# Self-attentions of a two-layer decoder trunk: the value products of a head pair placed directly behind a chunk of scores in TensorE's order, at five places

## The chip, the cores and the metric

The kernel runs on one core of one Trainium2 chip. The time is device time in microseconds (us) of the whole program, one execution, and the median over several executions. TensorE is the matrix engine (PE in the profile; PEld are its weight loads), VectorE is DVE, ScalarE is ACT, GpSimd is POOL, SyncE is SP and issues most of the DMAs. Each engine works through its own queue of instructions in the order in which the program lists them, and waits on semaphores (counters) that other engines raise.

## The reference

The input is 512 tokens of width 1024, float32, and a memory of 256 tokens. Two layers follow each other, each with a self-attention mixer, a cross-attention to the memory and a SwiGLU block. Only the self-attentions matter here:

```python
# layer 0: 8 heads of 64, causal; three dilated windows over the same scores,
# merged by their softmax denominators (the kernel folds them into one mask, m0)
q = partial_rope(heads(q), cos, sin)
k = partial_rope(heads(k), cos, sin)
att = dilated_attention(q, k, heads(v)).transpose(0, 2, 1, 3).reshape(Bsz, L, B_WIDTH)
return jnp.concatenate([rec, att], axis=-1) @ w_out      # rec: the recurrent branch
# layer 1: 16 query heads of 64 over 2 key heads, window of 128 keys, a sink per head
s = jnp.einsum('bhgnqd,bhnkd->bhgnqk', qb, kband).astype(jnp.float32) * (hd ** -0.5)
s = jnp.where(mask, s, NEG)
p = e / den
o = jnp.einsum('bhgnqk,bhnkd->bhgnqd', p.astype(v.dtype), vband)
return o.transpose(0, 2, 1, 3).reshape(Bsz, L, C_Q_WIDTH) @ w_out + b_out
```

## The kernel before

**The work.** Activations lie feature-major in SBUF (1024 features as 8 tiles of 128 partitions, 512 tokens along the free dimension). Every float32 weight is split into a high and a low part, and each product of two matrices is made of three TensorE matmuls: high by high, high by low, low by high (helper `product`, lines 777, 780 and 781, 512 columns each). Weights arrive over SP's queue in units of 512 KB; POOL makes the high part `w_hi` (line 704), DVE the low part `w_lo` (line 1422).

**A self-attention, head pair by head pair.** Heads are taken in pairs (p), since a head is 64 wide and two of them fill 128 partitions. For each pair five things happen, in this order:

1. *Scores* (TensorE, `mixer_scores` line 1112, `window_scores` line 1223): query block by keys, contraction over 64 rows, so the array is used as a tile of 64 by 128, written in the profile as 64*128. The scores of a pair are cut into chunks of query blocks: three in layer 0 (`mixer_plan`: blocks 0 and 1, block 2, block 3), two in layer 1 (`window_plan`).
2. *Maxima* (DVE, lines 1749 and 1850): mask, row maxima, result to `prob_mixer` or `prob_window` in SBUF.
3. *Exponentials* (ACT, lines 2414 and 2482), then reciprocals of the sums (DVE, lines 1757 and 1860), then the normalisation of the four query blocks of a head, head by head (POOL, `normalise_pair` line 683, `normalise_window` line 693).
4. *Turns* (TensorE, `mixer_turns` line 1130, `window_turns` line 1239): transposes of 128x128 blocks of probabilities into a PSUM bank, full array (128*128). DVE copies the first chunk of a head to SBUF (`mixer_copied` line 1765, `window_copied` line 1868), ACT the other chunks (lines 2426 and 2492); the results are `prob_t_mixer` and `prob_t_window`.
5. *Value products* (TensorE, `mixer_values` line 1143, `window_values` line 1252): values by turned probabilities, 64 output columns per head, so a tile of 128 by 64 (128*64). A pair is 40 matmul records in layer 0 and 28 in layer 1. The result goes through ACT (`f_hi`, line 2279) and DVE (`f_lo`, line 1562) to the output projection.

**TensorE's order.** It is written out by hand. In layer 0 (the "mixer") a loop over steps s issues, per step, the value products of a pair if `output_of(s)` names one (s = 7, 10, 13, 16 for pairs 0 to 3), the turns of step s (two chunks of some head, `turns_of`), the scores of step s if s < 12, and then a piece of a projection: half of a column block of the y projection (s < 8, 24 matmuls of 512 columns), a unit of the memory's keys (s = 8 to 11, lines 1035, 1038 and 1039, 24 matmuls of 256 columns), or a unit of the output projection. Scores of step s are those of pair s // 3, chunk s % 3. In layer 1 (the "window") the calls are listed one by one: `q_half` and `keys_half` are the projection pieces (`keys_half(j, e)`: 12 matmuls of 256 columns), and scores, turns and value products stand between them.

**What the TensorE steps wait for.** Turns wait for POOL's normalisation of their head, when their chunk is the first of a head (`s_prob`), and for the copy of the chunk that last used their PSUM bank. Value products wait for all copies of their pair:

```python
def window_values(p):
    pe.wait_ge(wn["s_pt_dve"], 2 * p + 2)
    pe.wait_ge(wn["s_pt_act"], 2 * p + 2)
    if p >= 2:
        pe.wait_ge(wn["s_o_lo"], p - 1)
```

Scores wait for DVE's maxima of the chunk before, as they reuse its banks. Copies of later heads wait for the value products that last read the same SBUF buffer (`s_head`): in the mixer those of heads 2 and 3 for pair 0, in the window those of head n for pair (n - 3) // 2.

**DVE's order in the window.** It is written by hand as well, and is the same before and after. Around pair 3 it is: copy of the first chunk of the pair's first head, `window_denominator(4)`, `window_maxima(5, 0)`, `rotate_pack(2)` (the rotary embedding of the last two query tiles, lines 1508 to 1511), copy of the first chunk of the pair's second head, `window_maxima(5, 1)`.

Of the kernel before, what the change touches and what calls it, by code (L numbers as in the profile page):

```python
# [104 lines left out]
STEPS, Y_UNITS = 12, 8  # L105
# [85 lines left out]
def trunk(nc, x, mem, w_in, w_gates, w_out0, w_qkv, w_out1, xa_wq, xa_wkv, xa_wo, w_gate_up, w_down,  # L191
          vectors, gains, mask0, mask1, rope_cos, rope_sin, identity, out):
    ctx = ExitStack()
    with ctx:
# [260 lines left out]
        def turns_of(s):  # L455

            if 4 <= s < STEPS + 4:
                return [((s - 4) // 3, *divmod(k, 3)) for k in (2 * ((s - 4) % 3), 2 * ((s - 4) % 3) + 1)]
            return []

        def output_of(s):

            return (s - 7) // 3 if 7 <= s < STEPS + 7 and s % 3 == 1 else None
# [306 lines left out]
        def _(pe):  # L770
# [330 lines left out]
            def mixer_scores(s):  # L1101
                p, c = divmod(s, 3)
                if s == 0:
                    pe.wait_ge(s_spread[0], PACK0)
                    pe.wait_ge(s_spread[1], PACK0)
                if s:
                    pe.wait_ge(mx["s_max"], 2 * s)
                for i in mx["chunks"][c]:
                    c0 = mx["start"][i] - mx["base"][c]
                    for e in range(2):  # L1110
                        r = slice(HD * e, HD * e + HD)
                        ins = pe.matmul(ps[:, mx["s_banks"][e], c0:c0 + P * (i + 1)], q0[r, p, i * P:(i + 1) * P],  # L1112
                                        k0[r, p, 0:P * (i + 1)], start=True, stop=True)
                        if i == mx["chunks"][c][-1]:
                            ins.then_inc(mx["s_scores"], 1)
# [58 lines left out]

            pe.wait_ge(s_free[GROUP0["mixer"] % 2], free_needed(GROUP0["mixer"]))
            for s in range(STEPS + 5):
                if output_of(s) is not None:
                    mixer_values(output_of(s))
                for item in turns_of(s):
                    mixer_turns(*item)  # L1180
                if s < STEPS:
                    mixer_scores(s)
                if s < Y_UNITS:
                    half_columns(mx, UNIT0["mixer"], s, s_y_done, s_y, 0)
                elif s < STEPS:
                    if s == Y_UNITS:
                        pe.wait_ge(s_y, DB)
                    memory_keys(0, (s - Y_UNITS,))
                else:
                    out0_unit(s - STEPS)  # L1190
            stage(*out0, first=5)

            for l in (0, 1):
                if l:
# [17 lines left out]
                    def window_scores(p, c):  # L1212
                        if c == 0:
                            pack_ = 0 if p < 3 else 1 if p < 6 else 2
                            pe.wait_ge(s_spread[pack_], SPREAD1[pack_])
                        x_ = 2 * p + c
                        if x_:
                            pe.wait_ge(wn["s_max"], 2 * x_)
                        for i in wn["chunks"][c]:
                            c0 = wn["start"][i] - wn["base"][c]  # L1220
                            for e in range(2):
                                r = slice(HD * e, HD * e + HD)
                                ins = pe.matmul(ps[:, wn["s_banks"][e], c0:c0 + wn["wide"][i]],  # L1223
                                                q1[r, p, i * P:(i + 1) * P],
                                                k1[r, p // 4, P * wn["first"][i]:P * (i + 1)], start=True, stop=True)
                                if i == wn["chunks"][c][-1]:
                                    ins.then_inc(wn["s_scores"], 1)

                    def window_turns(p, e, c):
                        n = 2 * p + e  # L1230
                        k = 2 * n + c
                        if k == 0:
                            pe.wait_ge(s_v1, 1)
                        if c == 0:
                            pe.wait_ge(wn["s_prob"], n + 1)
                        if k >= 2:
                            pe.wait_ge((wn["s_pt_dve"], wn["s_pt_act"])[c], n)
                        for x_, (i, j, src) in enumerate(wn["blocks"][c]):
                            ins = pe.transpose(ps[:, wn["t_banks"][c], P * x_:P * (x_ + 1)], wn["prob"][n][:, src:src + P],  # L1239
                                               ident[:])  # L1240
                        ins.then_inc(wn["s_turned"], 1)
# [6 lines that stand above are left out]
                        blocks = [b for c in wn["blocks"] for b in c]  # L1248
                        for x_, (i, j, src) in enumerate(blocks):
                            for e in range(2):  # L1250
                                n = 2 * p + e
                                ins = pe.matmul(ps[HD * e:HD * e + HD, wn["o_banks"][p % 2], P * i:P * (i + 1)],  # L1252
                                                v1[:, j, HD * (p // 4):HD * (p // 4) + HD], wn["prob_t"][n][:, src:src + P],
                                                start=x_ == 0, stop=x_ == len(blocks) - 1)
                        ins.then_inc(wn["s_head"], 1)
# [4 lines left out]
                    def keys_half(j, e):  # L1260
                        if j == 0:
                            pe.wait_ge(s_qkv1, 9 + e)
                        memory_keys(1, (j,), (e,))
# [38 lines left out]
                    keys_half(1, 0)  # L1302
                    window_turns(2, 0, 0)
                    window_scores(4, 0)
                    window_turns(2, 0, 1)
                    window_values(1)
                    window_turns(2, 1, 0)
                    window_scores(4, 1)
                    window_turns(2, 1, 1)
                    keys_half(1, 1)  # L1310
                    window_values(2)
                    window_turns(3, 0, 0)
                    window_scores(5, 0)
                    window_turns(3, 0, 1)
                    window_turns(3, 1, 0)
                    keys_half(2, 0)
                    window_turns(3, 1, 1)
                    window_scores(5, 1)
                    keys_half(2, 1)
                    window_values(3)  # L1320
                    window_turns(4, 0, 0)
                    window_turns(4, 0, 1)
                    window_scores(6, 0)
# [1456 lines left out]
```

## Time and profile before

| | |
|---|---|
| median of 3 runs | 1299.01 us (1298.58 to 1299.08) |
| the profiled execution, its time | 1298.76 us |
| the profiled execution, its span | 1297.0 us |
| granted TensorE clock, mean | 0.999 |
| TensorE busy | 1289.0 us, 99% of the span |
| VectorE, ScalarE, GpSimd busy | 71%, 41%, 20% of the span |

The span reaches from the first to the last instruction of the profile; the 1.8 us between span and time lie around it. A row of the timeline gives the start of an instruction (or of several that were merged, "x6"), how long it or they took from the first start to the last end, the engine, the line, and the operands. Matmuls are pipelined: the next one starts before the end of the last is drawn, so what a block of matmuls costs is read from its start to the start of the next block, not from its busy time. Numbers in square brackets at a row's end are idle time of that engine and what ended it.

### The profile page before, as it was taken

The page shows a single profiled execution, that of the slowest core. Times are in us where ns is not written, and L with a number is a line of the kernel's source. Part 1 is how long each engine was busy: PE and PEld are TensorE (multiplying, and loading weights), DVE is VectorE, ACT ScalarE, POOL GpSimd, SP SyncE. Part 2 cuts the span into 40 slices and gives each one's busy share as a digit, 9 for nine tenths or more (in the row PEclk, how much of TensorE's full clock was granted, in tenths as well). Part 3 has the DMA queues.
Part 4 walks back from the last instruction along what each step waited for, and adds up shares of the span by engine and source line. Part 5 has one row for each costly group of instructions (what it writes and reads, how often), then busy time and mean ns, then how long its engine had stood idle before and what let it go on. Part 6 is the DMA issues. An engine that isn't in the chain of part 4 may idle for free.

```text
span 1297.0 us, 20022 instructions
## 1 busy us (share of the span) xinstructions
PE 1289.0 (99%) x7566; PEld 1118.1 (86%) x7566; DVE 922.9 (71%) x1458; ACT 532.3 (41%) x1124; POOL 259.7 (20%) x294
## 2 busy tenths in 40 slices
PE   9999999999999999999999999999999999999998
PEld 8888778888888998899988878888888998899986
DVE  8997857447689984388955778557789983489842
ACT  5247356114533560056622347425433550166512
POOL 2212253311422002100021126413321002000020
PEclk9999999999999999999999999999999999999999
DMA  6333323233333333333233332133333323343232
GB/s 232 106 106 104 100 65 99 66 98 97 114 98 98 114 99 98 98 114 98 89 107 114 106 110 65 50 98 94 102 98 98 113 89 95 98 128 98 83 98 98
DMA packets 96685, 130.73 MB, mean 101 GB/s; under 512 B 5296, under 2 KB 61872, under 8 KB 96592
## 3 DMA queue, kind: packets, MB, share of 16 engines
q1 hardware_dynamic: 94960, 127.42, 31.8%
q10 hardware_dynamic: 1632, 2.05, 0.6%
q8 instruction: 60, 0.98, 0.3%
q14 instruction: 33, 0.27, 0.1%
HBM read 124.67 MB, written 2.10 MB: 98 GB/s over the span
## 4 chain that ended last, share of the span: by engine, by line
PE 96%; DVE 1%; issue 1%; DMA 1%; POOL 0%; ACT 0%; SPq 0%; DVEq 0%; POOLq 0%; ACTq 0%
PE ps L777 18%; PE ps L781 18%; PE ps L780 18%; PE ps L909 8%; PE ps L908 8%; PE ps L907 8%; PE ps L1394 1%; PE ps L1390 1%; PE ps L1393 1%; PE ps L1223 1%; PE ps L1239 1%; PE ps L1252 1%; PE ps L1112 1%; PE ps L1054 1%; PE ps L1057 1%
## 5 line engine op out<-in xcount | busy, mean ns | idle before, releaser
L704 POOL TENSOR_SCALAR w_hi<-raw 128x1024 fp32r<-128x1024 f32 x162 | 187.3, 1157 | 938.4 <-PE ps L909 368.2
L1422 DVE TENSOR_TENSOR w_lo<-raw,w_hi 128x1024 fp32r<-128x1024 f32 x161 | 206.0, 1285 | 178.5 <-POOL w_hi L704 176.6
L777 PE MATMUL ps<-f_hi,w_hi 128*128 128x512 f32 x720 | 281.1, 390 | 0.2 <-DVEq L1799 0.2
L781 PE MATMUL ps<-f_hi,w_lo 128*128 128x512 f32 x720 | 280.2, 389 | 0.0
L780 PE MATMUL ps<-f_lo,w_hi 128*128 128x512 f32 x720 | 280.2, 389 | 0.0
L908 PE MATMUL ps<-zq_lo,quad_hi 128*128 128x256 f32 x896 | 253.6, 283 | 0.0
L907 PE MATMUL ps<-zq_hi,quad_hi 128*128 128x256 f32 x896 | 253.5, 283 | 0.0
L908 PEld LDWEIGHTS ps<-zq_lo,quad_hi 128*128 128x128 f32 x896 | 172.0, 192 | 0.2
L907 PEld LDWEIGHTS ps<-zq_hi,quad_hi 128*128 128x128 f32 x896 | 172.0, 192 | 0.2
L777 PEld LDWEIGHTS ps<-f_hi,w_hi 128*128 128x128 f32 x720 | 135.1, 188 | 29.0 <-issue 0.8
L781 PEld LDWEIGHTS ps<-f_hi,w_lo 128*128 128x128 f32 x720 | 135.1, 188 | 28.1
L780 PEld LDWEIGHTS ps<-f_lo,w_hi 128*128 128x128 f32 x720 | 135.2, 188 | 27.9
L909 PE MATMUL ps<-zq_hi,quad_v_lo 128*128 128x256 f32 x512 | 144.9, 283 | 0.0
L777 PE MATMUL ps<-z_hi,w_hi 128*128 128x512 f32 x336 | 132.8, 395 | 0.1
L781 PE MATMUL ps<-z_hi,w_lo 128*128 128x512 f32 x336 | 130.9, 390 | 0.0
L780 PE MATMUL ps<-z_lo,w_hi 128*128 128x512 f32 x336 | 130.8, 389 | 0.0
L909 PE MATMUL ps<-zq_hi,quad_raw_lo 128*128 128x256 f32 x384 | 108.7, 283 | 0.0
L2600 ACT ACTIVATE quad_hi<-quad_raw 128x512 fp32r<-128x512 f32 x96 | 57.2, 621 | 114.7 <-DMA quad_raw<-in_w_gate_up 113.8
L909 PEld LDWEIGHTS ps<-zq_hi,quad_v_lo 128*128 128x128 f32 x512 | 98.3, 192 | 0.0
L2042 DVE TENSOR_TENSOR quad_v_lo<-quad_v,quad_hi 128x512 fp32r<-128x512 f32 x128 | 87.6, 687 | 3.0 <-ACT quad_hi L2600 3.0
L2042 DVE TENSOR_TENSOR quad_raw_lo<-quad_raw,quad_hi 128x512 fp32r<-128x512 f32 x96 | 63.8, 685 | 24.2 <-ACT quad_hi L2600 24.0
L2600 ACT ACTIVATE quad_hi<-quad_v 128x512 fp32r<-128x512 f32 x128 | 74.1, 623 | 13.4 <-DVE quad_v L2037 13.3
(259 smaller groups left out, 2020.8 us busy)
## 6 DMA issues: line engine op xcount, KB each, us to landing
quad_raw<-in_w_gate_up SPq DMA_DIRECT2D x64, 512.0 KB
raw<-in_w_down SPq DMA_DIRECT2D x44, 512.0 KB
raw<-in_w_gate_up SPq DMA_DIRECT2D x48, 256.0 KB
raw<-in_w_in SPq DMA_DIRECT2D x20, 512.0 KB
raw<-in_w_out SPq DMA_DIRECT2D x20, 512.0 KB
raw<-in_xa_wkv SPq DMA_DIRECT2D x16, 512.0 KB
raw<-in_w_in SPq DMA_DIRECT2D x16, 256.0 KB
raw<-in_xa_wq SPq DMA_DIRECT2D x8, 512.0 KB
```

The costliest lines, as they stand in the source:

```text
L704: pool.tensor_scalar(w_hi[:, slot], raw[:, slot], 1.0, 1.0, ALU.mult, ALU.mult).then_inc(s_hi, 1)
L777: ins = pe.matmul(o, whi, rhi, start=start, stop=False)
L780: pe.matmul(o, whi, rlo, start=False, stop=False)
L781: return pe.matmul(o, wlo, rhi, start=False, stop=stop)
L907: pe.matmul(o, whi, zh, start=start and k == 0, stop=False, skip_group_check=True)
L908: pe.matmul(o, whi, zl, start=False, stop=False, skip_group_check=True)
L909: ins = pe.matmul(o, wlo, zh, start=False, stop=k == 3, skip_group_check=True)
L1054: ins = pe.matmul(o, mh, w_hi[:, half, kk, :], start=k == 0, stop=False)
L1057: pe.matmul(o, mh, w_lo[:, half, kk, :], start=False, stop=False)
L1422: dve.tensor_tensor(w_lo[:, slot], raw[:, slot], w_hi[:, slot].bitcast(F32), ALU.subtract).then_inc(s_lo, 1)
L2042: dve.tensor_tensor(kind_lo(q, i), kind_full(q, i), kind_hi(i).bitcast(F32), ALU.subtract).then_inc(s_wl, 1)
L2600: act.activation(kind_hi(i), kind_full(q, i), ACT.Copy).then_inc(s_wh, 1)
```

## The change

The value products of mixer pairs 0 and 1 (steps 7 and 10) are issued behind the scores of their step, where they stood ahead of its turns. Pairs 2 and 3 (steps 13 and 16) stay ahead of the turns, since no scores are left there. In the window, the value products of pair 1 move ahead of one chunk of turns, those of pair 2 move behind a chunk of turns and a chunk of scores, and those of pair 3 move ahead of `keys_half(2, 1)`; all three then stand directly behind scores. Nothing is added or removed, and the other engines' programs are the same.

```diff
             for s in range(STEPS + 5):
-                if output_of(s) is not None:
+                if output_of(s) is not None and s >= STEPS:
                     mixer_values(output_of(s))
                 for item in turns_of(s):
                     mixer_turns(*item)
                 if s < STEPS:
                     mixer_scores(s)
+                if output_of(s) is not None and s < STEPS:
+                    mixer_values(output_of(s))
                 if s < Y_UNITS:
                     half_columns(mx, UNIT0["mixer"], s, s_y_done, s_y, 0)
...
                     keys_half(1, 0)
                     window_turns(2, 0, 0)
                     window_scores(4, 0)
+                    window_values(1)
                     window_turns(2, 0, 1)
-                    window_values(1)
                     window_turns(2, 1, 0)
                     window_scores(4, 1)
                     window_turns(2, 1, 1)
                     keys_half(1, 1)
-                    window_values(2)
                     window_turns(3, 0, 0)
                     window_scores(5, 0)
+                    window_values(2)
                     window_turns(3, 0, 1)
                     window_turns(3, 1, 0)
                     keys_half(2, 0)
                     window_turns(3, 1, 1)
                     window_scores(5, 1)
+                    window_values(3)
                     keys_half(2, 1)
-                    window_values(3)
                     window_turns(4, 0, 0)
```

The first place is TensorE's order at mixer step 10 (s = 10), between the unit of the memory's keys of step 9 and that of step 10. First before, then of the change; `prob_mixer_153` is the first head of pair 2, `prob_t_mixer_159` and `_160` the two heads of pair 1, and the 40 value products alternate between these two:

```order
L1143 MATMUL ps<-prob_t_mixer_159,v_89 64x128 [waits s_mixer_pt_act,s_mixer_pt_dve]
...
L1130 MATMUL ps<-ident,prob_mixer_153 128x128 [waits s_mixer_pt_act,s_mixer_prob]
L1130 MATMUL ps<-ident,prob_mixer_153 128x128 x2
...
L1112 MATMUL ps<-k_81,q_72 128x384 [waits s_mixer_max]
...
L1035 MATMUL ps<-mem_hi_59,w_hi 128x256 [waits s_weight_lo,s_mem_lo]
```

```order
L1130 MATMUL ps<-ident,prob_mixer_153 128x128 [waits s_mixer_pt_act,s_mixer_prob]
L1130 MATMUL ps<-ident,prob_mixer_153 128x128 x2
...
L1112 MATMUL ps<-k_81,q_72 128x384 [waits s_mixer_max]
...
L1143 MATMUL ps<-prob_t_mixer_159,v_89 64x128 [waits s_mixer_pt_act,s_mixer_pt_dve]
...
L1035 MATMUL ps<-mem_hi_59,w_hi 128x256 [waits s_weight_lo,s_mem_lo]
```

The turns of pair 2's first head, which wait for POOL (`s_mixer_prob`), now stand ahead of the value products and directly behind the products of step 9.

The second place is TensorE's order in the window around pair 3 (`prob_window_172` is its second head, `prob_t_window_187` and `_188` its turned probabilities, `prob_window_173` the first head of pair 4; the lines 1239, 1223 and 1252 are 1241, 1225 and 1254 in the changed file). Before, then of the change:

```order
L1239 MATMUL ps<-ident,prob_window_172 128x128 x3
L1223 MATMUL ps<-k_82,q_62 128x256 [waits s_window_max]
L1223 MATMUL ps<-k_82,q_62 128x256 x3
L1035 MATMUL ps<-f_hi,w_hi 128x256 [waits s_weight_lo,s_mem_lo]
...
L1252 MATMUL ps<-prob_t_window_187,v_92 64x128 [waits s_window_o_lo,s_window_pt_act,s_window_pt_dve]
...
L1239 MATMUL ps<-ident,prob_window_173 128x128 [waits s_window_pt_dve,s_window_prob]
```

```order
L1241 MATMUL ps<-ident,prob_window_172 128x128 x3
L1225 MATMUL ps<-k_82,q_62 128x256 [waits s_window_max]
L1225 MATMUL ps<-k_82,q_62 128x256 x3
L1254 MATMUL ps<-prob_t_window_187,v_92 64x128 [waits s_window_o_lo,s_window_pt_act,s_window_pt_dve]
...
L1035 MATMUL ps<-f_hi,w_hi 128x256 [waits s_weight_lo,s_mem_lo]
...
L1241 MATMUL ps<-ident,prob_window_173 128x128 [waits s_window_pt_dve,s_window_prob]
```

The value products, which wait for the copies of both heads by DVE and ACT, now stand ahead of the 12 products of `keys_half(2, 1)`.

The third place is DVE's order there, which is the same in both kernels:

```order
L1868 COPY prob_t_window_187<-ps 128x384 [waits s_window_head,s_window_turned]
...
L1508 STREAM_SHUFFLE rope_0_67<-pack_65 64x512 [waits s_pack2]
L1509 TENSOR_TENSOR rope_1_68<-pack_65,cos_t 64x512 [waits s_dve_chain]
L1510 TENSOR_TENSOR rope_0_67<-rope_0_67,sin_t 64x512
L1511 TENSOR_TENSOR pack_65<-rope_1_68,rope_0_67 64x512 [waits s_dve_chain]
L1868 COPY prob_t_window_188<-ps 128x384 [waits s_window_head,s_window_turned]
```

The copy of pair 3's second head, the last thing DVE owes the value products of that pair, stands behind the four instructions of the rotation.

## Rows read from the trace of the kernel before

**Rows 1.** The page: busy time by engine, and the granted TensorE clock in 40 slices
```profile
PE 1289.0 (99%) x7566; PEld 1118.1 (86%) x7566; DVE 922.9 (71%) x1458; ACT 532.3 (41%) x1124; POOL 259.7 (20%) x294
...
PEclk9999999999999999999999999999999999999999
```
**Rows 2.** Timeline of TensorE, mixer step 7: start us, us taken, what
```profile
190.16 0.39 PE L781 MATMUL ps<-z_hi,w_lo 128*128 128x512 f32 x1
190.48 2.40 PE L1143 MATMUL ps<-prob_t_mixer,v 128*64 128x128 f32 x40
192.82 0.88 PE L1130 MATMUL ps<-ident,prob_mixer 128*128 128x128 f32 x6
193.62 0.92 PE L1112 MATMUL ps<-k,q 64*128 64x384 f32 x4
194.47 0.50 PE L777 MATMUL ps<-z_hi,w_hi 128*128 128x512 f32 x1
```
**Rows 3.** Timeline of TensorE's weight loads, mixer step 7
```profile
192.82 0.64 PEld L1130 LDWEIGHTS ps<-ident,prob_mixer 128*128 128x128 f32 x6 [0.17 <-issue]
```
**Rows 4.** Timeline of TensorE, mixer step 4: turns directly behind products
```profile
168.22 0.40 PE L781 MATMUL ps<-z_hi,w_lo 128*128 128x512 f32 x1
168.46 0.82 PE L1130 MATMUL ps<-ident,prob_mixer 128*128 128x128 f32 x6
169.21 0.92 PE L1112 MATMUL ps<-k,q 64*128 64x384 f32 x4
```
**Rows 5.** Timeline of TensorE, window: value products behind scores, then ahead of products
```profile
781.44 0.93 PE L1223 MATMUL ps<-k,q 64*128 64x128 f32 x8
782.29 1.75 PE L1252 MATMUL ps<-prob_t_window,v 128*64 128x128 f32 x28
...
835.44 1.75 PE L1252 MATMUL ps<-prob_t_window,v 128*64 128x128 f32 x28
837.12 0.50 PE L777 MATMUL ps<-f_hi,w_hi 128*128 128x512 f32 x1
```
**Rows 6.** Timeline of TensorE, mixer step 10
```profile
209.54 0.28 PE L1039 MATMUL ps<-mem_hi,w_lo 128*128 128x256 f32 x1
...
212.21 0.87 PE L1130 MATMUL ps<-ident,prob_mixer 128*128 128x128 f32 x6
...
213.86 0.38 PE L1035 MATMUL ps<-mem_hi,w_hi 128*128 128x256 f32 x1
```
**Rows 7.** Timelines of TensorE, DVE and POOL, mixer steps 8 to 10
```profile
200.94 1.13 PE L1112 MATMUL ps<-k,q 64*128 64x512 f32 x4
...
206.34 1.29 DVE L1732 TENSOR_TENSOR xc<-xc,y_in 128x512 f32<-128x512 f32 x2 [2.32 <-ACT y_in L2402]
...
209.79 0.20 DVE L1757 RECIPROCAL stat<-stat 128x8 f32<-128x8 f32 x1
...
210.09 2.07 POOL L683 TENSOR_SCALAR prob_mixer<-prob_mixer,stat 128x128 f32<-128x128 f32 x4 [9.71 <-DVE stat L1757]
```
**Rows 8.** Timelines of TensorE and POOL, window, behind the value products of pair 2
```profile
797.56 1.02 PE L1239 MATMUL ps<-ident,prob_window 128*128 128x128 f32 x7
...
795.26 2.71 POOL L693 TENSOR_SCALAR prob_window<-prob_window,stat 128x128 f32<-128x128 f32 x4
```
**Rows 9.** Timeline of TensorE, window, around the value products of pair 3
```profile
800.37 1.13 PE L1223 MATMUL ps<-k,q 64*128 64x256 f32 x8
801.43 0.39 PE L1035 MATMUL ps<-f_hi,w_hi 128*128 128x256 f32 x1
...
803.06 1.75 PE L1252 MATMUL ps<-prob_t_window,v 128*64 128x128 f32 x28
804.74 0.98 PE L1239 MATMUL ps<-ident,prob_window 128*128 128x128 f32 x7
805.65 0.71 PE L1223 MATMUL ps<-k,q 64*128 64x128 f32 x6
```
**Rows 10.** Timeline of DVE, window: rotation, then the copy of pair 3's second head
```profile
799.03 0.73 DVE L1508 STREAM_SHUFFLE rope<-pack 64x512 f32<-64x512 f32 x1
...
802.30 0.54 DVE L1868 COPY prob_t_window<-ps 128x384 f32<-128x384 f32 x1
```

## The prediction

> **What bounds the kernel now.** I read the page first: TensorE is busy for 1289.0 of 1297.0 us, and its granted clock is at the top in all 40 slices [rows 1]. So the other engines cost nothing until they make TensorE wait, and a reordering on TensorE can move the time in two ways alone: through what a change of kind between neighbouring matmuls costs, and through waits that the new order opens or closes. The first is read from TensorE's timeline, from block start to block start; the second from the timelines of the engine that releases each moved block.
>
> *What a change of kind costs.* Products and turns use the whole array (128*128), scores a tile of 64*128, value products a tile of 128*64. Where the kind stays 128*128, turns start 0.24 us behind the last product of 512 columns [rows 4]. Where it becomes 128*64, the next start is 0.32 us behind the same product [rows 2], and the weight load of a block of another kind comes only together with its first matmul, after an idle stretch of the load path [rows 3]. Six turns then take 0.80 us to the next block instead of 0.75 [rows 2, 4]. So each change of kind costs about 0.1 us: the old matmul drains, and the new weights are loaded in the open.
>
> Scores followed by value products occur already in the window: scores start at 781.44, value products at 782.29 [rows 5]. That is 0.85 us for these scores, as long as a mixer chunk, also of 384 columns per head, takes ahead of products (193.62 to 194.47) [rows 2]; so I count scores to value products as a full change of kind.
>
> **The change, part by part.** At steps 7 and 10 the order products, values, turns, scores, products (four changes of kind) becomes products, turns, scores, values, products (three). In the window the count falls by one at each place too. No instruction is added, and no other queue is touched.
>
> *Step 7 (pair 0).* Before, from the last product at 190.16 to the next at 194.47: 4.31 us [rows 2]. After: product to turns 0.24 and six turns 0.75 [rows 4], scores 0.85, values 2.34 [rows 2]; sum 4.18. Gain 0.13 us. The value products end about 1.5 us later, so ACT and DVE, whose copies of head 2 wait for them, are later too; both have a projection piece of 24 products (over 5 us) before TensorE asks for anything from them, so I cost that at nothing.
>
> *Step 10 (pair 1).* Here the turns wait for POOL. POOL normalises pair 2's first head from 210.09 for 2.07 us, to 212.16 [rows 7], and the turns start at 212.21 [rows 6]: before, the value products filled just that time. After, TensorE is through with step 9 at 209.54 plus about 0.12 to 0.14 us, less the 0.13 gained, so at about 209.5, and next in its queue are these turns. Is POOL's work earlier in the new order? Its chain goes back from POOL to the reciprocal at 209.79, to DVE's work at 206.34, which waited for ACT's gelu, and through exponentials and maxima to the scores of step 8 at 200.94 [rows 7]. Those scores come 0.13 us earlier and no more; the scores of step 7, which do come 2.4 us earlier, are not what the chain waits for. So the turns start at 212.21 - 0.13 = 212.08, a wait of about 2.5 us. Behind it stand, in TensorE's queue, six turns 0.80, scores 0.85, values 2.34 [rows 2]: next product at 216.07 where it was 213.86 [rows 6]. This place costs 2.34 us, and the balance after it is +2.21. The bounds of this term: -0.26 (the wait is gone: one change of kind, and the 0.13 us that the turns already waited) and +2.47.
>
> *Window pair 1.* The value products stood behind a chunk of turns that waits for the same ACT copy and the turns ahead of that for the same DVE copy, so their move opens no wait. One change of kind less: gain 0.13, priced as step 7.
>
> *Window pair 2.* Again one change less, but the turns behind the value products hold the first chunk of pair 3's second head, and POOL ends that head's normalisation at 795.26 + 2.71 = 797.97 [rows 8]. Before, the block of turns starts at 797.56, its second part some 0.5 us later, just behind POOL [rows 8]. With TensorE earlier by another 0.13 these turns would wait for POOL instead. Gain 0; both places together 0.13. Bounds 0 and 0.2 gained.
>
> *Window pair 3.* The value products need DVE's copy of the second head, 802.30 to 802.84, queued behind the rotation that starts at 799.03 [rows 10]. Before, 12 products (801.43 to 803.06) hid that [rows 9]. After, scores start at 800.24 and take 1.06 (800.37 to 801.43) [rows 9], so TensorE asks at 801.30. The copy is earlier by the 0.13 of pair 1 (DVE is busy without a break up to it, from work that TensorE released there), done at 802.71; with about 0.1 us for the release, the values start at 802.8. Wait: 1.5 us. Then values 1.68 (835.44 to 837.12) [rows 5], 12 products 1.54 (1.63 less the drain ahead of values of 0.09), seven turns 0.86 (0.91 less the 0.05 of a late weight load) [rows 9]: next scores at 806.88 where they were 805.65. Against the 805.52 that they would have with the 0.13, the place costs 1.36 us. Bounds: -0.13 (copy in time) and +1.6 (nothing earlier on DVE).
>
> *Sum.* -0.13 + 2.34 - 0.13 + 0 + 1.36 = **+3.44 us**. What follows gives nothing back: TensorE had no other slack to lose there, and later releases on POOL, DVE and ACT start from TensorE's own blocks and shift with it. The profiled execution took 1298.76 us, so 1302.20; the median of the runs, 1299.01, lies 0.25 higher, so on its footing the time is **1302.4 us**. A measurement of this kernel tells about 0.2% (2.6 us) from no change, so the forecast, +0.26%, lies just outside that.
>
> **The rivals.**
>
> *A. Both waits come (the forecast).* 1302.4, and 1301.7 to 1303.2 with each wait off by a few tenths. For it: in this trace POOL ends 0.05 us and DVE's copy 0.22 us ahead of the block that needs them [rows 6, 7, 9, 10], so a move ahead by 2.6 or 1.6 us shows almost in full.
>
> *B. Step 10 waits, pair 3 does not* (DVE reaches its copy 1.5 us sooner): -0.13 + 2.34 - 0.13 - 0.13 = +1.95, 1301.0. Against it: DVE's order is fixed and it has no idle time before that copy.
>
> *C. Pair 3 waits, step 10 does not*: -0.13 - 0.26 - 0.13 + 1.36 = +0.84, 1299.9. It needs POOL 2.5 us sooner.
>
> *D. The other side: neither wait, only fewer changes of kind.* At step 10 the scores of step 7 run 2.4 us sooner in the new order; if what paces DVE and ACT were that backlog and not the scores of step 8, POOL would be done up to 2.4 us sooner. The point where it decides: POOL done by 209.5 and DVE's copy by 801.3. Then -0.13 - 0.26 - 0.13 - 0.13 = -0.65 (or -0.8 with a gain at pair 2), 1298.3. Against it: the chain starts at 200.94, and DVE sat idle for 2.32 us within it, waiting for ACT [rows 7], which a backlog would not show.
>
> *E. A wait takes the clock down.* After the idle 2.5 us TensorE would go on at 1.2 instead of 2.4 GHz for some stretch. Priced at one unit of step 10: 24 products at about 0.12 us each take 2.9 us, and 2.9 more at half clock, so 1305.3. Against it: all 40 slices of this trace show the full clock [rows 1]. The Trainium skill (TensorE: Matmul & The Clock Gate, section "Why this matters for your kernels") asks to leave no longer idle gaps between bursts of matmuls, since the clock falls behind them; no wait of this length stands in this trace's rows, so it neither agrees nor contradicts.
>
> **How the numbers follow.** A 0.72, B 0.09, C 0.05, D 0.05, E 0.06, and 0.03 for what I don't see. The range 1300.5 to 1303.8 takes in A with the bounds of its terms and B; C, D and E, with what is unseen, are the 2 in 10 left out. Slower by over 0.2% means above 1301.6: A but for its lower tail, and E: 0.72. Within 0.2%: B, C, D and that tail: 0.26. Faster by over 0.2% has no case among these, since all changes of kind together are worth 0.8 us: 0.02.
>
> **What the changed profile would show.** Step 10: turns of line 1130 with about 2.5 us idle ahead of them, ended by POOL's line 683. Window: line 1254 with about 1.5 us idle, ended by DVE's copy (line 1870). Waits of TensorE in total up by some 4 us, its busy time down by some 0.6. The scores-to-values step near 0.85 us for the same chunk. Clock still at 0.999. Wrong it would be if line 683 ended near 209.5, if the copy came before 801.3, if value products started behind scores without a drain (each 0.1 us better, 0.5 in all), or if a wait further on shrank and gave back what these two cost.

## The result, and the profile after

| | before | after |
|---|---|---|
| median | 1298.83 us (7 runs, 1298.58 to 1299.08) | 1303.39 us (7 runs, 1302.94 to 1303.62) |
| the profiled execution, its time and span | 1298.76 and 1297.0 us | 1303.46 and 1301.7 us |

The ratio is 1.0035, with a 95% interval of 1.0025 to 1.0045: the change costs 4.56 us, where 3.44 were forecast.

The page of the kernel after, busy time by engine, answers to [rows 1]:

```profile
PE 1290.0 (99%) x7566; PEld 1118.9 (86%) x7566; DVE 923.5 (71%) x1458; ACT 532.1 (41%) x1124; POOL 259.5 (20%) x294
```

TensorE is busy for 1.0 us more, not 0.6 less. The work is the same, so something ran slower. TensorE's waits in the kernel after (what it waited for, us in total, times, longest):

```profile
PE ps L1130 <- POOL prob_mixer L683: 2.4, 1, 2.4
PE ps L1254 <- DVE prob_t_window L1870: 1.4, 1, 1.4
PE ps L1067 <- DVE ones_r L1627: 1.1, 1, 1.1
```

The first two are the two waits of the forecast; the third, at the program's start, is in both kernels. TensorE's timeline of the kernel after, at mixer step 7, at step 10 and around pair 3 of the window (start us, us taken, what; it answers to [rows 2, 6, 9]):

```profile
189.95 0.39 PE L781 MATMUL ps<-z_hi,w_lo 128*128 128x512 f32 x1
190.18 0.82 PE L1130 MATMUL ps<-ident,prob_mixer 128*128 128x128 f32 x6
190.93 0.92 PE L1112 MATMUL ps<-k,q 64*128 64x384 f32 x4
191.77 2.40 PE L1143 MATMUL ps<-prob_t_mixer,v 128*64 128x128 f32 x40
194.10 0.50 PE L777 MATMUL ps<-z_hi,w_hi 128*128 128x512 f32 x1
...
209.16 0.28 PE L1039 MATMUL ps<-mem_hi,w_lo 128*128 128x256 f32 x1
211.82 1.54 PE L1130 MATMUL ps<-ident,prob_mixer 128*128 128x128 f32 x6 [2.39 <-POOL prob_mixer L683]
213.30 1.65 PE L1112 MATMUL ps<-k,q 64*128 64x384 f32 x4
214.88 2.52 PE L1143 MATMUL ps<-prob_t_mixer,v 128*64 128x128 f32 x40
217.32 0.39 PE L1035 MATMUL ps<-mem_hi,w_hi 128*128 128x256 f32 x1
...
803.67 1.14 PE L1225 MATMUL ps<-k,q 64*128 64x256 f32 x8
806.19 1.75 PE L1254 MATMUL ps<-prob_t_window,v 128*64 128x128 f32 x28 [1.38 <-DVE prob_t_window L1870]
807.87 0.39 PE L1035 MATMUL ps<-f_hi,w_hi 128*128 128x256 f32 x1
...
809.41 0.93 PE L1241 MATMUL ps<-ident,prob_window 128*128 128x128 f32 x7
810.27 0.93 PE L1225 MATMUL ps<-k,q 64*128 64x128 f32 x8
```

Read from the product ahead of a place to the first start behind it, against the same stretch before:

- Ahead of step 7 TensorE is 0.21 us earlier (189.95 for 190.16 [rows 2]). That arises far ahead of the change and differs from execution to execution.
- Step 7: 194.10 - 189.95 = 4.15, before 4.31 [rows 2]: -0.16.
- Step 10: 217.32 - 209.16 = 8.16, before 4.32 [rows 6]: **+3.84**, where +2.34 was forecast.
- From there to the scores of pair 3: 803.67 - 217.32 = 586.35, before 586.51 [rows 6, 9]: -0.16. It lies at pair 1: from the last block ahead of that place to the scores of pair 4's second half TensorE goes from 3.46 to 3.30 us late, and pair 2 changes nothing.
- Pair 3: 810.27 - 803.67 = 6.60, before 5.28 [rows 9]: **+1.32**, where +1.36 was forecast.

With the 0.21 us of the first line the sum is +4.63; the spans differ by 4.7. Step 10 alone costs 1.50 us more than forecast, and all else together 0.31 less. The wait there is as forecast, but behind it the six turns and the scores take 1.48 and 1.58 us to the next start, where they take 0.80 and 0.85 at full clock [rows 2]. Stretches of that place in the kernel after: the end of step 9, the wait, turns and scores, value products, step 10's products. The columns are the stretch, its length, then busy us (and count) of PE, PEld, DVE, ACT and POOL, the granted clock, the DMA share and GB/s:

```profile
208.00:209.40 1.40, 1.40 (x13) 1.23 (x11) 1.40 (x8) 1.04 (x4) 0.00 (x0) 1.00 0.78 272
209.40:211.80 2.40, 0.04 (x1) 0.00 (x0) 1.99 (x5) 1.43 (x7) 2.10 (x5) 0.99 0.15 57
211.80:214.90 3.10, 3.08 (x12) 1.67 (x12) 1.78 (x2) 0.00 (x0) 3.10 (x4) 0.50 0.00 0
214.90:217.30 2.40, 2.40 (x42) 2.25 (x40) 1.51 (x5) 0.00 (x0) 1.90 (x3) 0.95 0.00 0
217.30:219.00 1.70, 1.70 (x16) 1.68 (x15) 0.76 (x1) 1.56 (x5) 0.00 (x0) 1.00 0.06 6
```

The granted clock is 0.50, 1.2 instead of 2.4 GHz, from the first turn behind the wait until the value products start, and back at 1.00 for the products. The clock fell at the wait, which was rival E's mechanism, on top of the forecast's waits. That the wait is the cause is shown further down, by filling it. The Trainium skill (TensorE: Matmul & The Clock Gate, section "Why this matters for your kernels") wants no long idle gaps between bursts of matmuls, as the clock falls behind them. This trace agrees that it falls, but the gap, 2.39 us, is shorter than those that the section warns of; the measurement decides.

### The profile page after: what moved, and what is told of

The parts are those of the page before. It is cut to its first block, busy times and chain, and to the rows that moved or that the text cites. A ratio compares the mean times of both kernels' runs of the same rounds, so it can differ in the third digit from the quotient of the medians.

```text
span 1301.7 us, 20022 instructions
## 1 busy us (share of the span) xinstructions
PE 1290.0 (99%) x7566; PEld 1118.9 (86%) x7566; DVE 923.5 (71%) x1458; ACT 532.1 (41%) x1124; POOL 259.5 (20%) x294
## 4 chain that ended last, share of the span: by engine, by line
PE 96%; DVE 2%; issue 1%; DMA 0%; POOL 0%; ACT 0%; SPq 0%; DVEq 0%; POOLq 0%; ACTq 0%
PE ps L777 18%; PE ps L780 18%; PE ps L781 18%; PE ps L909 8%; PE ps L908 8%; PE ps L907 8%; PE ps L1392 1%; PE ps L1396 1%; PE ps L1395 1%; PE ps L1225 1%; PE ps L1254 1%; PE ps L1241 1%; PE ps L1112 1%; PE ps L1143 1%; PE ps L1130 1%
```

## The experiments

The theory after the result: two waits, of 2.4 and 1.4 us, and 1.5 us for slow matmuls behind the first. Rivals: the wait alone costs what step 10 costs and the clock is an accident of one trace; the change of kind is worth more or less than 0.15; pair 3 waits for something else than DVE's order. The kernel before measured 1298.72 to 1298.78 beside all of these (medians of 15 to 27 runs).

**The mixer's two places alone** (layer 0 as changed, window as before):

```diff
-                if output_of(s) is not None:
+                if output_of(s) is not None and s >= STEPS:
                     mixer_values(output_of(s))
...
+                if output_of(s) is not None and s < STEPS:
+                    mixer_values(output_of(s))
```

> Only steps 7 and 10 of layer 0 are reordered; the window is as before. My theory (each place acts by itself; step 7 gains one change of kind, step 10 costs a wait for POOL and, since the changed kernel's trace shows it, a stretch at 1.2 GHz behind that wait): -0.15 + 3.8 = +3.7 us against before, some 1302.5, with an idle of 2.4 us ahead of the turns of step 10 and the granted clock at about 0.5 for some 3 us. Rival (the clock's fall has nothing to do with this wait, or needs both): the clock stays, +2.2 us.

Measured: 1302.49 us, +3.71, ratio 1.0029 (1.0016 to 1.0042). The six executions run from 1300.74 to 1303.97. In the profiled one the wait is 2.39 us again, and from the turns to the next product it is 211.81 to 217.38, 5.57 us, as in the kernel after (5.50). The clock falls at another moment, though. Three stretches of that place, in the columns of the table above:

```profile
211.80:212.40 0.60, 0.59 (x5) 0.59 (x6) 0.00 (x0) 0.00 (x0) 0.60 (x1) 0.99 0.00 0
212.40:215.80 3.40, 3.40 (x21) 2.00 (x21) 2.73 (x6) 0.00 (x0) 3.40 (x6) 0.50 0.00 0
215.80:217.30 1.50, 1.50 (x30) 1.40 (x26) 0.48 (x1) 0.00 (x0) 0.98 (x1) 1.00 0.00 0
```

The first 0.6 us of turns still run at full clock, the rest of the turns, the scores and more of the value products at half. In the kernel after the clock was down before the first turn. So behind the same wait the fall can come at its end or a little later, at nearly the same price.

**The window's three places alone** (the window's part of the diff, layer 0 as before):

> Only the three places of layer 1 are reordered. My theory: -0.14 at pair 1, 0 at pair 2, +1.3 at pair 3 (a wait of 1.4 us for DVE's copy), so +1.2 us, within 0.2% of before; no fall of the clock. Rival (waits in the window are shared with the delay that layer 0 brings): another size of the wait, under 0.5 or over 2 us.

Measured: 1299.68 us, +0.90, ratio 1.0009 (0.9999 to 1.0019), in ten executions. The two halves add up to 4.61, the whole change cost 4.56: as far as these medians tell, they act independently. The window costs 0.3 less than forecast, because the wait ahead of the value products of pair 3 is 0.99 us in this trace and not 1.38.

**DVE's copy ahead of the rotation** (the kernel after, and in DVE's program):

```diff
                     window_maxima(5, 0)
+                    window_copied(3, 1)
                     rotate_pack(2)
-                    window_copied(3, 1)
                     window_maxima(5, 1)
```

> The changed kernel with one line moved on DVE: the copy of pair 3's second head ahead of the rotation of the last query tiles. My theory (the wait of 1.4 us is the queue on DVE, not the copy itself): the wait ahead of pair 3's value products goes, and the scores of pair 6 start 1.4 us or so earlier than in the changed kernel, unless the rotation, now 0.5 us later, makes them wait for its DMA (then 0.2 to 0.8 us of it come back). Total -0.7 to -1.4 us against the changed kernel. Rival (the value products wait for ACT's copy or for the output of pair 1): the wait stays.

Measured: 1301.52 us, +2.74, ratio 1.0022 (1.0012 to 1.0031). TensorE's timeline of this kernel around pair 3:

```profile
802.44 1.13 PE L1225 MATMUL ps<-k,q 64*128 64x256 f32 x8
803.51 1.75 PE L1254 MATMUL ps<-prob_t_window,v 128*64 128x128 f32 x28
...
807.57 0.93 PE L1225 MATMUL ps<-k,q 64*128 64x128 f32 x8
```

No bracket stands behind the value products: the wait is gone, and the place takes 5.13 us where it took 5.28 before [rows 9], the gain of a change of kind. So it was DVE's order. The ten executions fall into two heaps, five from 1300.61 to 1300.95 and five from 1302.09 to 1302.66, with means 1.6 us apart. The mean granted clock of each execution is on record to a thousandth: 0.999 or 1.000 in the lower heap, 0.998 in four of the upper and 0.999 in one. The profiled one is of the lower heap, has the same wait of 2.39 us at step 10, and no slow stretch behind it.

**The wait filled** (the kernel after, and ten matmuls that compute nothing, into the PSUM bank that the turns are about to overwrite, ahead of step 10's turns):

```diff
+            FILL = 10
+
+            def warm_bank(b, count):
+                for _ in range(count):
+                    pe.matmul(ps[:, b, 0:P], ones[:], ones[:], start=True, stop=True)
...
                 for item in turns_of(s):
+                    if s == 10 and item[2] == 0:
+                        wait_copied(pe, 3, 1)
+                        warm_bank(mx["t_banks"][0], FILL)
                     mixer_turns(*item)
```

> The changed kernel with 10 matmuls of ones by ones (128 columns each) ahead of the turns of step 10, into the PSUM bank that the turns then overwrite; they take about 2.2 us at the full clock, as long as TensorE waits there. Nothing of the output changes. My theory (the wait of 2.4 us is what took the clock down, and the slow stretch costs about 1.5 us beside the wait): the turns start at the same time as in the changed kernel, the granted clock stays at 1.0 and the next product comes 1.4 to 1.6 us earlier than in the changed kernel. Rival 1 (the fall comes from something else, such as the transposes): no gain. Rival 2 (the slow stretch costs nothing, since other engines bound it): the clock stays and the time does too.

Measured: 1301.68 us, +2.90, ratio 1.0024 (1.0014 to 1.0034), nine of ten executions from 1301.21 to 1302.04 and one at 1302.91. TensorE's timeline at step 10, and the stretch of turns and scores:

```profile
209.47 2.40 PE L1073 MATMUL ps<-ones_r 128*128 128x128 f32 x20
212.02 0.87 PE L1136 MATMUL ps<-ident,prob_mixer 128*128 128x128 f32 x6 [0.15 <-POOL prob_mixer L683]
```

```profile
211.80:214.90 3.10, 2.95 (x33) 2.17 (x34) 1.81 (x3) 0.00 (x0) 3.10 (x5) 1.00 0.00 0
```

The turns start no sooner, as they wait for the same POOL instruction. But the clock is 1.00, they take 0.87 us, and the median is 1.71 us under that of the kernel after, of which up to 0.4 may be the shorter wait at pair 3 (0.99 in this trace). This separates the two costs of step 10: POOL's wait, which stays, and the slow matmuls, which need TensorE to have been idle. The execution at 1302.91 has a mean clock of 1.000, so what made it longer is not the clock.

**The kernel after once more**, to see whether its own executions split as well:

> The changed kernel itself, beside the other variants of this group on one chip. The mixer-only and copy-first runs fell into two heaps about 1.6 us apart. My theory (the heaps are executions with and without a stretch at 1.2 GHz behind the wait of step 10): here too the times lie near 1301.8 (no fall) or near 1303.4 (fall), with nothing between but the 0.4 us by which the wait of pair 3 varies. Rival (the changed kernel always falls): all at 1303.4.

Measured: 1303.29 us; the five are 1301.53, 1302.05, 1303.29, 1303.78 and 1304.11. The profiled one is the fastest. Its timeline of TensorE at step 10 and pair 3, then the stretch of turns and scores:

```profile
211.75 0.88 PE L1130 MATMUL ps<-ident,prob_mixer 128*128 128x128 f32 x6 [2.39 <-POOL prob_mixer L683]
212.56 0.92 PE L1112 MATMUL ps<-k,q 64*128 64x384 f32 x4
213.40 2.40 PE L1143 MATMUL ps<-prob_t_mixer,v 128*64 128x128 f32 x40
215.74 0.38 PE L1035 MATMUL ps<-mem_hi,w_hi 128*128 128x256 f32 x1
...
804.19 1.75 PE L1254 MATMUL ps<-prob_t_window,v 128*64 128x128 f32 x28 [0.99 <-DVE prob_t_window L1870]
```

```profile
211.80:214.90 3.10, 3.10 (x38) 2.39 (x40) 2.08 (x3) 0.00 (x0) 3.10 (x4) 1.00 0.00 0
```

It is the same program with the same wait, once with and once without the slow stretch: 5.50 us and 3.99 us from the turns to the next product. So the fall costs **1.5 us**, and it comes in some executions and not in others. By their times it came in 20 of the 28 executions that have this wait: 7 of 7 of the result, 5 of 6 of the mixer alone, 5 of 10 with the copy first, 3 of 5 here. DVE's timeline of the two traces at the rotation shows the two sizes of the other wait. The kernel after as first profiled, then this run:

```profile
803.83 0.96 DVE L1512 TENSOR_TENSOR rope<-rope,sin_t 64x512 f32<-64x512 f32 x1
804.82 0.85 DVE L1513 TENSOR_TENSOR pack<-rope,rope 64x512 f32<-64x512 f32 x1
805.60 0.54 DVE L1870 COPY prob_t_window<-ps 128x384 f32<-128x384 f32 x1
```

```profile
802.19 0.68 DVE L1512 TENSOR_TENSOR rope<-rope,sin_t 64x512 f32<-64x512 f32 x1
802.90 0.77 DVE L1513 TENSOR_TENSOR pack<-rope,rope 64x512 f32<-64x512 f32 x1
803.60 0.54 DVE L1870 COPY prob_t_window<-ps 128x384 f32<-128x384 f32 x1
```

The two operations take 0.36 us longer in the first, and the wait is 1.38 instead of 0.99. The trace that the forecast was made from had the long pair too (802.30 less 799.03, 3.27 us, from the rotation's start to the copy [rows 10]; this run takes 2.91, 800.69 to 803.60).

**The three places that open no wait** (step 7 and pairs 1 and 2 changed; step 10 and pair 3 as before):

```diff
-                if output_of(s) is not None:
+                if output_of(s) is not None and s != 7:
...
+                if s == 7:
+                    mixer_values(output_of(s))
```

> The changed kernel without its two waits: step 10 and pair 3 as before, step 7, pair 1 and pair 2 as changed. My theory (one change of kind less is worth 0.13 to 0.15 us, and pair 2's is eaten by POOL): -0.28 us against before, span 1296.7, no difference that a timing can show. Rival (the order behind scores costs something hidden, such as later copies on ACT and DVE): no gain or a loss, seen as an idle of TensorE in the trace.

Measured: 1298.42 us, -0.30, ratio 0.9997 (0.9988 to 1.0006). Two changes of kind at 0.15 and nothing at pair 2: as expected, though 0.3 us is less than the timing alone can tell from nothing; the span is 0.5 shorter.

**Scores, then values, then turns** (at steps 7 and 10 and at pair 2 the scores go first; pair 1 as changed, pair 3 as before), so that turns flow into products without a change of kind:

```diff
+                first = output_of(s) is not None and s < STEPS
+                if first:
+                    mixer_scores(s)
                 if output_of(s) is not None:
                     mixer_values(output_of(s))
                 for item in turns_of(s):
                     mixer_turns(*item)
-                if s < STEPS:
+                if s < STEPS and not first:
                     mixer_scores(s)
...
                     keys_half(1, 1)
+                    window_scores(5, 0)
                     window_values(2)
                     window_turns(3, 0, 0)
-                    window_scores(5, 0)
                     window_turns(3, 0, 1)
```

> Another order with the same count of changes of kind: at steps 7 and 10 and at window pair 2 scores, values, turns (the turns, which wait for POOL, stay behind the value products); pair 1 as changed, pair 3 as before. My theory (what cost time was the turns ahead of the value products, not the neighbourhood of scores and values): no wait of 2.4 us, no slow clock, -0.15 at step 7, -0.26 at step 10 (less up to 0.3 if the scores of step 10 wait for DVE's maxima), -0.14 and -0.1 in the window: -0.4 to -0.65 us against before, 1298.2 to 1298.4. Rival (scores ahead of the turns make TensorE wait for the maxima instead): an idle of 0.5 us or more ahead of the scores of step 10, and no gain.

Measured: 1298.55 us, -0.17, ratio 0.9999 (0.9990 to 1.0008): a miss, less than half of what was expected. TensorE's timeline at pair 2 of this kernel shows where the rest went:

```profile
796.26 0.98 PE L1242 MATMUL ps<-ident,prob_window 128*128 128x128 f32 x7
797.55 0.52 PE L1242 MATMUL ps<-ident,prob_window 128*128 128x128 f32 x3 [0.31 <-DVE prob_t_window L1871]
```

With the scores gone from between them, the next head's turns wait 0.31 us for DVE's copy of the turns just ahead. The scores had been cover there. POOL would have held these turns nearly as long: its normalisation of that head ends at 797.17 in this trace. From the turns ahead of pair 2 to those behind its products this kernel takes 7.61 us (791.72 to 799.33), the kernel before 7.31 (792.53 to 799.84), and this 0.3 us is what is missing from the expected gain.

**A shorter wait at step 10** (layer 0 only; at step 10 scores, turns, values, so that 0.85 us of scores fill part of the wait):

```diff
+                if s == 10:
+                    mixer_scores(s)
                 for item in turns_of(s):
                     mixer_turns(*item)
-                if s < STEPS:
+                if s < STEPS and s != 10:
                     mixer_scores(s)
+                if output_of(s) is not None and s < STEPS:
+                    mixer_values(output_of(s))
```

> Layer 0 alone is changed, and at step 10 the scores stand ahead of the turns (scores, turns, values): the same change as the mixer-only run, but the wait for POOL is cut in two, some 0.2 us ahead of the scores and 1.4 us ahead of the turns. My theory (the wait costs what it lasts, and the long idle is what takes the clock down): TensorE idles 1.6 us in all, the next product comes 1.3 us later than before, 1300.0 in all, and no run at the higher heap; no stretch at 0.5 in the trace. Rival (any idle ahead of these turns can take the clock down): a second heap 1.6 us above stays.

Measured: 1300.10 us, +1.38, ratio 1.0010 (1.0001 to 1.0019), eleven executions in one heap (1299.89 to 1300.43). TensorE's timeline:

```profile
211.97 0.88 PE L1130 MATMUL ps<-ident,prob_mixer 128*128 128x128 f32 x6 [1.36 <-POOL prob_mixer L683]
```

The turns behind 1.36 us of idle take 0.88 us, full speed, and no execution shows the 1.5 us more, where behind 2.39 us 20 of 28 did. The place takes 5.81 us (209.30 to 215.11) for 4.32.

**A longer wait at step 10** (layer 0 only, as changed, and two more POOL multiplications by 1.0 ahead of pair 2's normalisation, which change no value):

```diff
+                if p == 2:
+                    late = mx["prob"][4][:, mx["start"][3]:mx["start"][3] + BANK]
+                    for i in range(2):
+                        pool.tensor_scalar(late, late, 1.0, 1.0, ALU.mult, ALU.mult).then_inc(s_late, 1)
+                        pool.wait_ge(s_late, i + 1)
                 for e in range(2):
```

> The mixer-only kernel with two more multiplications by 1.0 on POOL ahead of pair 2's normalisation (128x512, 0.7 us each), which lengthen TensorE's wait at step 10 from 2.4 to some 3.8 us and change no value. My theory (the wait costs what it lasts, and a longer idle takes the clock down more surely): every execution has the slow stretch, 1302.4 + 1.4 = 1303.8 in one heap, none near 1302.1. Rival (the fall is a matter of chance that the length does not change): two heaps again, near 1302.1 and 1303.8.

Measured: 1304.41 us, +5.63, ratio 1.0042 (1.0029 to 1.0056), five executions from 1303.84 to 1305.09. TensorE's timeline at step 10, and the stretches of turns and scores and of the value products:

```profile
213.08 1.54 PE L1136 MATMUL ps<-ident,prob_mixer 128*128 128x128 f32 x6 [3.77 <-POOL prob_mixer L689]
214.55 1.65 PE L1118 MATMUL ps<-k,q 64*128 64x384 f32 x4
216.13 3.58 PE L1149 MATMUL ps<-prob_t_mixer,v 128*64 128x128 f32 x40
219.64 0.39 PE L1041 MATMUL ps<-mem_hi,w_hi 128*128 128x256 f32 x1
```

```profile
213.20:216.50 3.30, 3.30 (x14) 1.89 (x16) 2.05 (x3) 0.00 (x0) 3.30 (x5) 0.50 0.00 0
216.50:219.50 3.00, 3.00 (x40) 2.97 (x36) 2.00 (x5) 0.00 (x0) 1.54 (x2) 0.65 0.00 0
```

The wait is 3.77 us, 1.38 longer than in the mixer-only kernel. Turns to next product take 6.56 us instead of 3.99: the slow clock costs 2.6 us here, more than behind the shorter wait, as part of the value products ran slow too. That holds for the profiled execution, 1304.90, and by its time for one more, 1305.09; their mean clocks are 0.996 and 0.997. The other three, 1303.84, 1303.91 and 1304.41 at 0.998, 0.998 and 0.999, lie where the usual 1.5 us would put them: most of the mixer-only kernel's executions are at 1302.3 to 1302.8, and 1.38 more is 1303.7 to 1304.2. No execution came near 1302.1 us, the mixer-only kernel's fastest (1300.74) and 1.38. But if each falls with the chance of 20 in 28, five of five do so in about one case of five, so it isn't shown that the longer wait makes the fall certain.

**Fewer changes of kind, no wait** (steps 7 and 10 as scores, values, turns; pair 1 as changed; the rest as before), the best version that these results point to:

> The kernel before with the moves alone that open no wait: steps 7 and 10 in the order scores, values, turns, and window pair 1 as changed; pairs 2 and 3 as before. My theory from the traces of the other runs (each change of kind less is worth 0.1 to 0.25 us, and nothing waits): -0.25 - 0.11 - 0.15 = -0.5 us against before, 1298.2, at the edge of what a timing shows. Rival (copies that come later on ACT and DVE eat it, as they did at pair 2 in the scores-values-turns run): within 0.2 us of before, with an idle of TensorE somewhere in the trace.

Measured: 1298.34 us, -0.44, ratio 0.9997 (0.9988 to 1.0006). In its trace step 7 gives about 0.2, step 10 about 0.1 and pair 1 0.15 us, which together is the 0.44. The direction is right, but no timing of this size tells it from the kernel before.

## Why the prediction was right or wrong

**What a change of kind costs: right.** Forecast 0.13 a place; 0.16 at step 7 and 0.16 at pair 1. Scores to value products is a full change of kind: the 0.84 us of step 7 (190.93 to 191.77) is what the same scores take ahead of products [rows 2]. The argument that reordering can gain under 1 us in all was right, and the best version gains 0.44.

**Step 7 and pair 1: right** within 0.03 us each. **Pair 2: right**, nothing gained, and for the reason given. TensorE at the seven turns behind the place, and at the next turns behind the products. The first row is from the kernel before, where the seven start at 797.56 [rows 8]; the others are from the kernel after:

```profile
799.84 0.60 PE L1239 MATMUL ps<-ident,prob_window 128*128 128x128 f32 x4
800.70 1.17 PE L1241 MATMUL ps<-ident,prob_window 128*128 128x128 f32 x7
803.14 0.60 PE L1241 MATMUL ps<-ident,prob_window 128*128 128x128 f32 x4
```

Ahead of the place the kernel after is 3.30 us late, at the seven turns 3.14, and at the next four 3.30 again: the 0.16 us that one change of kind less gave is gone within the seven turns. In them TensorE waits 0.2 us for POOL's line 693, and in the kernel before it has no such wait.

**Step 10, the wait: right.** Forecast about 2.5 us and +2.34 in all; 2.39 us, and without the slow clock the place costs +2.3 (209.09 to 215.74 in the second run of the kernel after, 6.65 for 4.32 [rows 6]). The chain back from POOL to the scores of step 8 held. POOL in the kernel after:

```profile
209.70 2.07 POOL L683 TENSOR_SCALAR prob_mixer<-prob_mixer,stat 128x128 f32<-128x128 f32 x4 [9.72 <-DVE stat L1759]
```

It started at 209.70 where it was 210.09 [rows 7], earlier by what TensorE was earlier (0.21 and 0.16), and not by the 2.4 us of rival D.

**Step 10, the clock: wrong.** This is the step that failed: the sum let the matmuls behind the wait run at full clock, and gave rival E 0.06. They ran at half in most executions of the kernel after, and with the wait filled by other matmuls they did not. Behind E stood only that no slice of the trace showed a lower clock, but that trace had no wait of this length either, so it was no evidence against. E's price, 2.9 us, was set by the unit of products behind step 10. What ran slow were turns, scores and the first value products, and it cost 1.5 us. The terms as forecast with this one added, 3.44 + 1.5 = 4.94, stand against 4.63 in the trace, and the 0.3 us between are the 0.21 that TensorE was early ahead of step 7 and 0.03 to 0.04 at each of the other places. That 1303.4 us still lies within 1300.5 to 1303.8 is in part luck: the range was drawn for the waits alone, E stood outside it at 1305.3, and the fall happened to cost about half of that price.

**Pair 3: right in mechanism, its size one of two.** The wait is for DVE's copy behind the rotation: moving the copy takes it away. It is 1.38 or 0.99 us (forecast 1.5), and the place costs +1.32 or about +0.9 (forecast 1.36). Which of the two comes is decided by DVE's two operations in the rotation. POOL's normalisation runs beside them in both traces, so what decides it was not found and stays open.

**Nothing given back, nothing lost later: right.** Place by place the differences come to 4.63 of 4.7 us.

**What stays open.** What decides in which executions the clock falls behind 2.4 us of idle: the idle stretch is 2.39 in all the traces of these kernels, with and without the fall, and where the clock falls it does so at different moments. One execution with the wait filled (1302.91, mean clock 1.000) and one of the mixer-only kernel (1303.97, 0.997) lie a microsecond over their fellows and have no trace of their own; the clock is no cause for the first and may be one for the second. When the copy goes first, about 0.2 us of the 1.5 saved at pair 3 is not seen in the end. Its trace shows where that goes: seven turns at 813.11 wait 0.2 us for ACT's copy of line 2494, which they don't in the kernel after. Whether ACT is late there because of the later rotation was not tried.

## What to carry to other kernels

Price a reordering on a saturated engine by what each block that moves waits for: the end of its releaser against the new time at which the engine asks. Both waits here could be read to within a few tenths from the kernel before, while all that fewer changes of kind could give was put at 0.8 us. A block that waits for another engine belongs behind work that does not, and taking cover away from in front of it shows in full. Then ask what TensorE does right behind a new wait: if the wait is longer than any that the trace shows without harm, the full clock seen so far proves nothing about it.

## What the runs showed of the hardware

| TensorE idle | what followed |
|---|---|
| 1.36 us (step 10 shortened) | full clock in the trace; 11 executions within 0.54 us |
| 0.99 and 1.38 us (pair 3) | full speed in every trace |
| 2.39 us (step 10) | clock 0.50 in the traces of the kernel after and the mixer alone, 1.00 in two others; 1.5 to 1.6 us where it fell; by their times 20 of 28 executions |
| 3.77 us (step 10 lengthened) | clock 0.50 and 2.6 us in the trace; all 5 executions high, two of them by as much, three by about the 1.5 us above |
| filled with ten matmuls that compute nothing | full clock; the wait itself stays |

At clock 0.50 the six turns take 1.54 us for 0.88, the scores of 384 columns 1.65 for 0.92. And one DVE operation of 64x512, a multiplication of two tensors in SBUF, takes 0.96 or 0.68 us in different executions of one program. The wait behind it was 1.38 us in the trace with the one and 0.99 us with the other.
